# Samples' column halves on both partition halves, norms three tiles ahead, and a reordered start in a hybrid decoder layer

**Trace summary.** One profiled execution on the slowest core, in us unless ns is written; L12 is line 12 of the kernel. 1 busy time (PEld: TensorE's weight loads), 2 busy tenths in 40 slices (PEclk: granted clock), 3 DMA queues, 4 the chain that ended last, 5 costly groups with the idle time before them and its releaser, 6 DMA issues.

```text
span 713.3 us, 10239 instructions; the slowest of 8 cores (709.6 to 713.3 us)
## 1 busy us (share of the span) xinstructions
PE 697.2 (98%) x3843; PEld 331.0 (46%) x3843; DVE 468.9 (66%) x614; ACT 342.8 (48%) x525; POOL 101.5 (14%) x165
## 2 busy tenths in 40 slices
PE   8799999999999999999999999999999999999996
PEld 3345444444454444444444444444444444444443
DVE  4789574789898989889983321412313257887886
ACT  4786444866868586686863112021021133443342
POOL 2578331010101001010111001000100010000000
PEclk9999999999999999999999999999999999999999
DMA  8965053230303033030346411311131585556534
GB/s 169 263 211 89 1 89 58 47 59 2 61 1 59 5 56 50 11 60 1 59 65 148 73 30 30 60 30 30 30 60 30 115 178 154 175 152 186 177 105 126
DMA packets 38506, 58.91 MB, mean 83 GB/s; under 512 B 20085, under 2 KB 20533, under 8 KB 38074
## 3 DMA queue, kind: packets, MB, share of 16 engines
q0 software_dynamic: 12240, 25.20, 22.4%
q1 hardware_dynamic: 26064, 32.99, 15.5%
q10 hardware_dynamic: 154, 0.07, 0.1%
HBM read 69.40 MB, written 9.72 MB: 111 GB/s over the span
## 4 chain that ended last, share of the span: by engine, by line
PE 89%; DVE 3%; DMA 3%; POOL 2%; issue 1%; ACT 0%; POOLq 0%; DVEq 0%; SPq 0%; ACTq 0%
PE psA L443 62%; PE psA L602 8%; PE psA L625 7%; PE psA L430 5%; PE psA L451 2%; PE psA L472 2%; PE psA L642 2%; DMA ring<-wst 1%; POOL smalls L1189 1%; DVE zy L917 1%; DMA ylru<-xin 1%; PE psA L462 1%; DMA zy<-zy 1%; PE psA L418 1%; DVE ylru L1138 0%
## 5 line engine op out<-in xcount | busy, mean ns | idle before, releaser
L443 PE MATMUL psA<-hT,ring 128*128 128x512 bf16 x1536 | 338.3, 379 | 0.7 <-DVE zy L917 0.5
L443 PEld LDWEIGHTS psA<-hT,ring 128*128 128x128 bf16 x1536 | 148.4, 98 | 175.6 <-issue 1.6
L1185 POOL DMA_DIRECT2D ring<-wst x80 | 43.3, 550 | 394.4 <-PE psA L482 213.5
L1063 DVE SCALAR_TENSOR_TENSOR S<-S,psA 128x1024 f32<-128x1024 f32 x16 | 19.4, 1220 | 110.1 <-PE psA L443 110.1
L1189 POOL TENSOR_TENSOR smalls<-smalls,nhalf 128x2 f32<-128x2 f32 (+2 forms) x68 | 52.6, 778 | 166.8 <-DVE smalls L1107 127.3
L978 DVE SCALAR_TENSOR_TENSOR mg<-mg,pv 128x1024 f32<-128x1024 f32 x48 | 61.6, 1283 | 21.1 <-ACT mg L717 20.0
L794 ACT ACTIVATE S<-psA,hb 128x1024 f32<-128x1024 f32 x16 | 17.9, 1116 | 118.3 <-PE psA L443 116.9
L625 PE MATMUL psA<-hT,zy 128*128 128x512 bf16 (+2 forms) x280 | 62.1, 373 | 0.0
L430 PE MATMUL psA<-ring,hT 128*128 128x512 bf16 (+1 forms) x272 | 61.5, 379 | 0.0
L602 PE MATMUL psA<-ring,mg 128*128 128x512 bf16 (+1 forms) x272 | 61.3, 379 | 0.1
L443 PE MATMUL psA<-zy,ring 128*128 128x512 bf16 x256 | 56.6, 379 | 0.0
(11 more groups left out here) (136 smaller groups left out, 813.4 us busy)
## 6 DMA issues: line engine op xcount, KB each, us to landing
ring<-wst POOLq DMA_DIRECT2D x80, 256.0 KB, 5.8
hT<-xin SPq DMA_DIRECT2D x16, 512.0 KB, 4.5
yout<-ylru SPq DMA_DIRECT2D x16, 512.0 KB, 3.2
ylru<-xin SPq DMA_DIRECT2D x10, 512.0 KB, 10.7
mg<-xin SPq DMA_DIRECT2D x6, 512.0 KB, 12.1
hT<-wpg POOLq DMA_DIRECT2D x2, 1024.0 KB, 17.2
S<-pin POOLq DMA_DIRECT2D x1, 1056.0 KB, 11.4
wab<-wabx POOLq DMA_DIRECT2D x1, 512.0 KB, 5.3
```

What stands on the lines that cost most here:

```text
L443: m = mm(psA[:, BANKS[key][h], :], lhsT=ring[:, i % NRING, k, :], rhs=src[:, k, c0:c0 + 512], start=(k == 0), stop=(k == KC - 1))
L1063: stt(out=ta(v), in0=ta(v), scalar=1.0, in1=pair(("bA", v)), op0=ALU.add, op1=ALU.mult)._wait_ge(pe_bA, v + 1).then_inc(dve_t1, 1)
L1185: ge.dma_start(out=ring[:, i % NRING].rearrange("p k n -> p (k n)"), in_=wst[i]).then_inc(d_o if i >= O0 else d_r[i % NRING], 16)
```

**Starting point.**

| | before |
|---|---|
| time, median of 3 | 715.96 us (714.48 to 717.05) |
| profiled execution | 714.66 us, span 713.3 us |
| TensorE busy | 697.2 us (98%) |
| VectorE busy | 468.9 us (66%) |
| ScalarE busy | 342.8 us (48%) |
| GpSimd busy | 101.5 us (14%) |
| TensorE busy, 20 to 30 us / 30 to 40 us | 6.20 / 8.01 us |
| TensorE busy, 680 to 700 us / 700 to 714 us | 18.91 / 8.19 us |
| VectorE busy, 660 to 680 us | 17.00 us |

**Computes.**

```python
h = rms_norm(x, norm_pre)
u, v, g_sg, x_lru, g_lru = split(h @ w_in, 5 x 1024)
z = rms_norm(v per group of 256, sg_norm)            # 4 groups
s = chunk_spatial_mix(z, sg_w, sg_b)                 # causal, chunks of 128
y_sg = u * s * silu(g_sg)
xc = causal_conv(x_lru, width 4)
h_t = a_t h_{t-1} + sqrt(1 - a_t^2) (i_t xc_t)       # RG-LRU, block gates r, i
y_lru = h_t * silu(g_lru)
g_a, g_b = split(sigmoid(h @ w_merge + b_merge))
merged = g_a * (y_sg @ w_branch_sg) + g_b * (y_lru @ w_branch_lru)
x = x + rms_norm(merged @ w_out, norm_post)
x = x + sigmoid(x @ w_ple_gate + b) * (p @ w_ple)
# also returned: conv and LRU states, z of the samples
```

**Modification.** Tile 16's two column halves go to the two partition halves: matmuls for columns 0 to 511 write partitions 0 to 63, those for 512 to 1023 write partitions 64 to 127 of the same bank, alternating by contraction step. Its v comes once, in the last step. Its sums of squares, one for each half, are added by a small f32 matmul (`fold`). In the output stage norms and residuals run three tiles ahead of the gate. In the first steps the loads of weight chunks 4 to 7 are issued three steps later, the norm of v comes one step later, the bias rows are handled in steps 13 and 14, the third broadcast comes after the first two v tiles, and there are 6 warming matmuls for 14. PSUM banks are renumbered to fit.

```diff
 def v_step(j):
     out = []
-    if 1 <= j <= NT:
+    if 1 <= j < NT:
         out.append((0, j - 1))
-    if 1 + LAG <= j <= NT + LAG:
+    if 1 + LAG <= j < NT + LAG:
         out.append((1, j - 1 - LAG))
+    if j == NT + LAG:
+        out.append((0, NT - 1))
...
             def v_half(half, t):
...
                 for k in range(KC):
-                    i = mm(psA[0:n, b, :].rearrange("p (s t) -> p s t", s=4), lhsT=hT[:, k, t * 128:t * 128 + n],
-                           rhs=ring[:, 4 * half:4 * half + 4, k, :], start=(k == 0), stop=(k == KC - 1))
+                    for hf in range(2) if t == NT - 1 else (half,):
+                        p0 = 64 * hf if t == NT - 1 else 0
+                        i = mm(psA[p0:p0 + n, b, :].rearrange("p (s t) -> p s t", s=4), lhsT=hT[:, k, t * 128:t * 128 + n],
+                               rhs=ring[:, 4 * hf:4 * hf + 4, k, :], start=(k == 0), stop=(k == KC - 1), skip_group_check=(t == NT - 1))
...
             transposes(0)
-            warm_up(7)
+            warm_up(2)
             transposes(1)
-            warm_up(7)
-            te.wait_ge(act_nrm, NROW)
+            warm_up(4)
             v_half(0, 0)
             v_half(0, 1)
+            broadcast_bias()
             transposes(2)
...
             def out_proj(t):
...
+                if t == NT - 1:
+                    for k in range(KC):
+                        for hf in range(2):
+                            i = mm(psA[64 * hf:64 * hf + 64, pair_o(t), :].rearrange("p (s t) -> p s t", s=4), lhsT=mg[:, k, TPR:NTOK],
+                                   rhs=ring[:, o0 + 4 * hf:o0 + 4 * hf + 4, k, :], start=(k == 0), stop=(k == KC - 1), skip_group_check=True)
+                    i.then_inc(pe_o, 1)
+                    return
...
+            def fold_sums():
+
+                te.wait_ge(dve_fold, 2)
+                te.wait_ge(act_sso, NT)
+                c0 = so(NT - 1)
+                mm(psA[:, pair_o(NT - 1) + 1, 0:1], lhsT=fold, rhs=smalls[:, c0:c0 + 1], start=True, stop=True).then_inc(pe_fold, 1)
...
             def gate(t):
...
+                if t == NT - 1:
+                    for q in range(2):
...
+                        for k in range(KC):
+                            for hf in range(2):
+                                s0 = 4 * hf + 2 * q
+                                i = mm(psA[64 * hf:64 * hf + 64, 6 + q, 0:256].rearrange("p (s t) -> p s t", t=128), lhsT=x1T(t)[:, k, 0:64],
+                                       rhs=wg[:, s0:s0 + 2, k, :], start=False, stop=(k == KC - 1), skip_group_check=True)
+                        i.then_inc(pe_G, 1)
+                    return
...
             for t in range(NT - 1):
                 gate(t)
+                if t == NT - 4:
+                    fold_sums()
                 if t:
                     ple(t)
...
-            split_rows()
             ms_x(0)
             norm_x(0)
-            setup_rows()
             ms_x(1)
             for j in range(NSTEP + 2):
                 if j < NT and j % 2:
                     copy_hT(j)
-                of_step(j - 1, 1, ms_v)
+                if j < NT + 2:
+                    of_step(j - 1, 1, ms_v)
                 if j + 1 < NT:
                     norm_x(j + 1)
                 if j + 2 < NT:
                     ms_x(j + 2)
-                of_step(j - 1, 0, norm_v)
-                of_step(j, 0, ms_v)
+
+                if j - 1 <= LAG:
+                    of_step(j - 1, 0, ms_v)
+                if j - 2 <= LAG:
+                    of_step(j - 2, 0, norm_v)
...
             def ms_o(t):
...
+                if t == NT - 1:
+                    ve.wait_ge(pe_fold, 1)
+                ss = psA[:, pair_o(t) + 1, 0:1] if t == NT - 1 else smalls[:, c0:c0 + 1]
...
             for t in range(NT):
-                if t + 2 < NT:
-                    ms_o(t + 2)
-                    out_norm(t + 2)
+                if t + 3 < NT:
+                    ms_o(t + 3)
+                    out_norm(t + 3)
                 if t < NB:
                     gate_bias(t)
-                if t + 2 < NT:
-                    residual(t + 2)
+                if t + 3 < NT:
+                    residual(t + 3)
                 out_gate(t, 0)
                 out_gate(t, 1)
-            out_gate(NT - 1, 2)
...
         def gpsimd_engine():
...
             for j in range(NSTEP + 1):
-                if j < 4:
-                    refill(4 + j)
-                rstd_v(j - 1, 1)
+                if 3 <= j < 7:
+                    refill(1 + j)
+                if j < NT + 2:
+                    rstd_v(j - 1, 1)
```

More of the change, by code:

```diff
@@ L72, in bank_plan @@
             take(("v",) + hv, [V_NO[hv] % 6])
-    pair = 0
+    pair = 1
     def take_pair(key):
@@ L81, in bank_plan @@
         a, b = 2 * c, 2 * c + 1
-        for key, p in ((("xl", a), 0), (("xl", b), 1), (("u", a), 2), (("s", a), 3), (("u", b), 0), (("s", b), 1), (("gl", a), 3),
-                       (("g", a), 2), (("r", a), 0), (("i", a), 1), (("gl", b), 3), (("r", b), 2), (("i", b), 0), (("sm", c), 1),
-                       (("g", b), 3)):
+        for key, p in ((("xl", a), 3), (("xl", b), 0), (("u", a), 1), (("s", a), 2), (("u", b), 3), (("s", b), 0), (("gl", a), 2),
+                       (("g", a), 1), (("r", a), 3), (("i", a), 0), (("gl", b), 2), (("r", b), 1), (("i", b), 3), (("sm", c), 0),
+                       (("g", b), 2)):
             take(key, [2 * p, 2 * p + 1])
@@ L99, in bank_plan @@
             take_pair(("smb", c))
[L100 to L103, removed]
+    take(("O", 0), [4, 5])
+    take(("O", 1), [2, 3])
+    take(("G", 0), [6, 7])
+    take(("P", 0), [0, 1])
     return banks, before
@@ L377, in bankT, with pair_o, bank_g, bank_p @@
         def bankT(b): return psA[:, b, :].bitcast(BF16).rearrange("p (k t) -> p k t", k=KC)
-        def pair_o(t): return 2 * ((t + 1) % 2)
-        def bank_g(t): return 0 if t == 15 else 4
-        def bank_p(t): return 2 if t == 16 else 6
+        def pair_o(t): return 2 + 2 * ((t + 1) % 2)
+        def bank_g(t): return 2 if t == 15 else 6
+        def bank_p(t): return 4 if t == NT - 1 else 0
+        fold = words(hT, 32768, 128)
+        def cols(t): return 512 if t == NT - 1 else 1024
         def l0(u): return (u % 2) * 1024
@@ L492, in broadcast_norms, with broadcast_bias @@
                 te.wait_ge(dve_const, 1)
-                for q in range(5):
+                for q in range(4):
                     if q % 2 == 0:
-                        te.wait_ge((d_npre, d_nsg, d_bsb)[q // 2], 16)
-                    i = mm(psA[:, (2 + q) % 6, :], lhsT=one_f[:], rhs=norms[:, q * 512:(q + 1) * 512], start=True, stop=True)
-                    if q % 2 or q == 4:
+                        te.wait_ge((d_npre, d_nsg)[q // 2], 16)
+                    i = mm(psA[:, 2 + q, :], lhsT=one_f[:], rhs=norms[:, q * 512:(q + 1) * 512], start=True, stop=True)
+                    if q % 2:
                         i.then_inc(pe_nrm, 1)
+            def broadcast_bias():
+                te.wait_ge(act_nrm, 2)
+                te.wait_ge(d_bsb, 16)
+                mm(psA[:, 5, :], lhsT=one_f[:], rhs=norms[:, 2048:2560], start=True, stop=True).then_inc(pe_nrm, 1)
             te.wait_ge(pool_id, 1)
@@ L513, in tensor_engine @@
                     transposes(j)
+                if j == 6:
+                    te.wait_ge(act_nrm, NROW)
                 for half, t in v_step(j):
@@ L616, in gate @@
                     te.wait_ge(act_tgt, 16)
-                te.wait_ge(d_x1T[t % 3], 16 * (t // 3 + 1))
-                for b, c0, w in ((4, 0, 512), (5, 512, 256), (0, 768, 256)) if t == NT - 1 else ((bank_g(t), 0, 512), (bank_g(t) + 1, 512, 512)):
+                te.wait_ge(d_x1T[t % 3], 16 * (t // 3 + (2 if t == NT - 1 else 1)))
+                if t == NT - 1:
+                    for q in range(2):
+                        for hf in range(2):
+                            mm(psA[64 * hf:64 * hf + 64, 6 + q, 0:256], lhsT=ones_b[:, 0:64], rhs=bghi[:, hf * 512 + q * 256:hf * 512 + q * 256 + 256],
+                               start=True, stop=False, skip_group_check=True)
+                        for k in range(KC):
+                            for hf in range(2):
+                                s0 = 4 * hf + 2 * q
[3 more added lines that the diff above has]
+                    return
@@ L619, in gate @@
+                for hf in range(2):
                     if t == 0:
-                        te.wait_ge(d_wg[c0 // 512], 16)
-                    s0 = c0 // 128
+                        te.wait_ge(d_wg[hf], 16)
+                    b = bank_g(t) + hf
                     if t >= NB:
-                        mm(psA[0:n, b, 0:w], lhsT=ones_b[:, 0:n], rhs=bghi[:, c0:c0 + w], start=True, stop=False, skip_group_check=True)
+                        mm(psA[0:n, b, :], lhsT=ones_b[:, 0:n], rhs=bghi[:, hf * 512:(hf + 1) * 512], start=True, stop=False, skip_group_check=True)
@@ L630, in ple @@
             def ple(t):
```

(186 more changed lines are left out.)

56 lines of the change are left out of this document (29 added, 27 removed).

**Predicted.** TensorE, busy for 98% of the span, was taken as the bound, so only shorter matmul work or its few idle stretches could give time: 2.3 + 3.6 + 2.3 = 8.2 us, to 707.8 us, range 704.0 to 712.5.

**Effect.** Change in run time: +0.44%.

The kernel after takes 719.04 us (median of 10 runs, 717.28 to 719.71); the kernel before takes 715.36 us beside it. The ratio is 1.0044, with a 95% interval of 1.0032 to 1.0055. The forecast was 707.8 us, in a range of 704.0 to 712.5. Ratios here compare undisturbed runs on the same chip, so they need not equal the quotient of two medians.

A forecast was written before the change was run, and what follows sets the result against it.

The forecast's parts named there:

- the 2.3 us that it counted for the first steps: First steps: moved weight loads and VectorE no longer waiting for GpSimd's power return 2.3 of 5.8 us TensorE idle time.
- The start: First 40 us: casts and bias step leave the first two norms, loads move back; 2.3 us counted in all.
- close to its limit there: First steps, 20 to 40 us: VectorE's load was why only 2.3 of TensorE's 5.8 us idle was counted back.
- The pairs: Samples' 64-wide matmuls on both output halves: a pair takes the time of one, 3.6 us saved in all.
- the two savings: Paired samples' matmuls in v and in the output projection: 1.8 us saved in each.
- The end: Last gate: its wait for the samples' transposed copy goes, but the fold holds gate 14 some 3 us; 2.3 us gain.
- 4.1 us together: Output projection's pairs, counted at 1.8 us, and the end, counted at 2.3 us.
- The slower outcome: Pairs take turns, half switches add time, fold's wait and later v norms idle TensorE some 5 us: 719 us; slower, chance 0.05.
- 4.1 us less had been counted: Before the middle stage: 2.3 us from the first steps and 1.8 us from the samples' paired v matmuls.

**Why the prediction was wrong.**

**The main cause is the late weight loads, which the prediction counted as a gain.** The loads of weight chunks 4 to 7 were moved from steps 0 to 3 of GpSimd's loop to steps 3 to 6. The prediction saw that they load beside tile 3's x (through another queue, but over the same 16 DMA engines, whose busy share was 1.02 from 20 to 30 us before), and read their move as less contention, part of the 2.3 us that it counted for the first steps. That relief came: tile 3's x landed at 18.99 us instead of 21.96 on the profiled core (17.5 to 19.7 us on the eight cores, 18.2 to 22.0 before), and the wait for it fell from 4.00 to 0.18 us. But the prediction never asked when the weights are needed. The second half of the v columns starts at step 8 and needs all four chunks; TensorE was ready at 38.8 us, the last chunk had been issued at 32.90 us while x tiles were still loading, and the matmuls could start at 44.25 us only. TensorE waited 5.42 us (3.5 to 5.4 us on the eight cores). Putting the loads back into the kernel after took it from ratio 1.0044 to 0.9961 against the kernel before, 5.9 us. Moving them in the kernel before, and nothing else, took it to 1.0082, also 5.9 us. The step that failed is this term: a move that was counted as a gain cost 5.9 us.

**A wait of TensorE cost more than its length.** After the 5.42 us wait eight matmuls took 3.57 us for 1.89 and eight transposes 1.06 for 0.61, 2.1 us more; the granted clock over 40 to 50 us was 0.66, with matmuls on its lower level of 1.2 GHz. The prediction priced idle time by its length alone. The Trainium skill, page TensorE: Matmul & The Clock Gate, section What's actually happening, lists two states of the clock gate, 1.2 GHz when idle and 2.4 GHz when busy; the trace agrees, with 3.57 against 1.89 us for eight matmuls of the same shape.

**The start gave nothing, where 2.3 us were counted.** Taking the casts and the bias step (on two rows each, not single rows as the prediction had it), one broadcast and eight of the 14 warming matmuls out of the way let the first v matmuls start at 15.08 us on the profiled core, where they had started at 18.66 on that of before. But the next ones then waited 2.77 us, to 19.74, for a copy on VectorE that stands behind the mean of tile 2, whose x had landed at 17.66 us only (16.81 before). The work that left the start was not on the path; x was. VectorE, which the prediction called close to its limit there, had been busy for 14.7 of the 20 us from 20 to 40 us.

Putting the weight loads back shows the contention from its other side: chunk 4 was then issued at 9.5 to 11.5 us, earlier than in the kernel before (13.1 to 15.9 us on the eight cores), and tile 2's x landed at 18.4 to 20.3 us instead of 15.9 to 18.1. With the loads back and the fold out of the way of gate 14, TensorE waited 1.3 to 4.6 us for the copy ahead of the second tile's v matmuls, and the granted clock over 20 to 30 us was 0.53 to 0.83 on seven of eight cores; in the kernel before one core of eight had 0.83, behind a wait of 3.23 us and with all 14 warming matmuls. So the middle stage started no earlier than before, though the samples' v had become shorter. Whether the later x or the fewer warming matmuls made that loss was not tried.

The bias rows cost VectorE time again in steps 13 and 14: it was busy for 19.84 of 20 us from 60 to 80 us, and TensorE idled for 1.51 us there, where it had idled for none (VectorE 14.82 us). This cost, too, is read from traces and was not tried alone.

**The pairs were right.** The samples' matmuls on 64 columns were expected to take half their time in pairs on both output halves. Sixteen took 1.92 us, where 3.64 us stood before; the sixteen of the last gate piece took 1.07 us. The last 88 matmuls of the v stage, with the samples' sixteen among them, took 17.56 us for 19.51 on every core. So the two savings were 1.7 and 1.95 us, where 1.8 each had been counted. They are part of the 4.4 us by which TensorE's busy time fell, as are the eight warming matmuls that went; matmuls at half speed took some of it back. The Trainium skill, page TensorEngine Tiling (Array Packing), section Key Properties, says that different tiles can run matmuls in parallel; the trace agrees, with 1.92 for 3.64 us.

**The end was right in its parts and wrong in its sum.** The samples' sums of squares are added by a small matmul, the fold; their power and norm then stand on GpSimd and VectorE ahead of the bias add of tile 13, for which the gate matmuls of tile 14 wait. The prediction had this hold gate 14 for some 3 us, and the trace shows 3.15 (0.66 before). It counted a net gain of 2.3 us all the same. On the profiled core the gap's price was higher, since the eight gate matmuls behind it took 3.31 us for 1.89. With the bias add moved ahead of the samples' norm the gap fell to 0.51 us and the kernel took 3.4 us less than with the change, ratio 0.9997 against before. From gate 14 to the end of VectorE's work the change does save time: 692.89 to 711.22 us before, 697.25 to 713.11 after, 18.3 against 15.9 us; but gate 14 starts later by the fold's wait. From the first matmul of the middle stage to the end the eight cores took 620.0 to 622.7 us before, 619.2 to 621.3 with the change, and 617.2 to 617.5 with the change and the bias add moved. The output projection and the end had been counted at 4.1 us together; by the medians of the cores (620.3 and 617.4 us) they came to 2.9 once the fold's wait was gone. The stores at the end are now four for three, and the span ends 3.2 us behind VectorE's last instruction, where it was 2.1; that 1.1 us was not in the sum either.

**The sum.** The forecast was a gain of 8.2 us, and a loss of 3.1 us was measured. With the loads put back and the bias add moved the kernel is 5.2 us faster than before (ratio 0.9927), so what the change adds beside these two costs was worth about two thirds of the forecast; the late loads and the fold's wait cost some 8.4 us together. The remaining 3.0 us of the miss stay open in their parts. In the profiled execution of that kernel, the slowest of its four, the middle stage started at 92.0 us by the median of the cores, where the kernel before has 90.7 and 4.1 us less had been counted, so most of what is missing there lies in the first steps. The slower outcome that the prediction did name, 719 us, is close to the 719.04 us measured, but by luck: it rested on pairs that take turns, and they did not.

**What to carry to other kernels.**

When a load is moved later, write down three times before counting a gain: when it is now issued, how long such a load takes to land in that stretch, and when its first user is ready. Less contention for one stream is worth at most what that stream's wait costs, and the delayed stream may be waited for in full. A new dependent chain (here a sum, a power and a norm) goes behind the instruction that the busiest engine waits for next, not ahead of it: moving that one instruction ahead of the chain was worth 3.4 us here.

**What had not been expected of the hardware.**

Whether the clock falls after a gap differed between cores of one run: the gap before gate 14 was 3.15 us on all eight, but on three cores the eight matmuls behind it took 2.72 to 3.31 us, on the others 1.89. From the first matmul of the middle stage to the end the three took 621.0 to 621.3 us, the five 619.2 to 619.5. With the weight loads put back, seven of eight cores ran slow behind the same 3.15 us. The metric is the slowest of eight cores, so a cost that falls on only some cores still counts.

The f32 fold of one column, two matmul records, took 0.28 us on TensorE; its price was the chain behind it, not the matmul.
